# Sample attention of a hybrid decoder step: queries ordered by key head, scores in column halves, values against stationary weights

### Which function is being tuned?

```python
def nsa_attend(q, gates, pos_q, kc, vc, ksb, vsb, kw, vw, pos_w):     # per sample: 8 tokens
    s = einsum("bqgrd,bngd->bqgrn", q, kc) * scale                     # 127 compressed keys
    p_cmp = masked_softmax(s, m_cmp)
    o_cmp = einsum("bqgrn,bngd->bqgrd", p_cmp, vc)
    imp = cmp_to_sel(sum(p_cmp, axis=3), n_sel)                        # 33 blocks of 64 keys
    score = where(forced, inf, where(causal, imp, -inf))
    vals, idx = top_k(score, 16)
    kg, vg = ksb[bi, gi, idx], vsb[bi, gi, idx]
    p = masked_softmax(einsum("bqgrd,bqgksd->bqgrks", q, kg) * scale, m_sel)
    o_sel = einsum("bqgrks,bqgksd->bqgrd", p, vg)
    p = masked_softmax(einsum("bqgrd,bsgd->bqgrs", q, kw) * scale, m_win)   # window of 512 keys
    o_win = einsum("bqgrs,bsgd->bqgrd", p, vw)
    return gates[..., 0:1] * o_cmp + gates[..., 1:2] * o_sel + gates[..., 2:3] * o_win
...
return (o.reshape(B, T, ATT_W) * silu(z)) @ w_out
```

### Which lines change?

Rows are ordered key head, token, head of the group, where they were token, key head, head of the group. So the first two key heads own rows 0 to 63 and the other two rows 64 to 127, and each score matmul has 64 stationary columns and writes its own half of the rows of the bank. The weights, turned, become the stationary operand (32 columns of one key head), and the values move (64 columns): the three branches gather in three column ranges of one bank. The scale and gate are applied to these sums, which are then turned once (`turn_output`) and multiplied by the z gate (`gated_out`) two steps later. The mask of the selected blocks and the row minimum of the negated scores are one instruction. The loops over samples are unrolled, and the copies of queries and compressed values on GpSimd are gone. The mask of the window is built later on GpSimd, in four parts.

```diff
-        with eng.Fori(0, NB // 2 - 1) as it: ...
+        for b in range(NB + 1):
+            step(b, b % 2, scores=b < NB, output=b > 0)
...
# GpSimd
-        dst = qbd[h].rearrange("p b a (q g r) -> p b a q g r", q=TS, g=NKV)[:, :, gp, :, gp * 2 + g2, r]
+        dst = qbd[h].rearrange("p b a (g q r) -> p b a g q r", g=2, q=TS)[:, :, gp, g2, :, r]
...
# ScalarE: scores of the selected branch are negated
-        act.activation(v, v, ACT.Exp, bias=sst[:, 8 + n:9 + n], accum_out=sst[:, 10 + n:11 + n])
+        act.activation(v, v, ACT.Exp, bias=sst[:, 8 + n:9 + n], scale=(1.0, -1.0)[n], accum_out=sst[:, 10 + n:11 + n])
...
# VectorE
-        dve.tensor_scalar(parts[n], parts[n], sst[:, 14 + n:15 + n], None, ALU.mult).then_inc(e_scl, 1)
...
-        dve.scalar_tensor_tensor(p[:, k0:k0 + 512]..., pick..., -NEG, s_bank[n]..., ALU.mult, ALU.add).then_inc(e_ma, 1)
+        dve.tensor_tensor_reduce(p[:, k0:k0 + 512]..., s_bank[n]..., pick..., -1.0, BIG,
+                                 ALU.add, ALU.min, sst[:, 19 + n:20 + n]).then_inc(e_ma, 1)
...
-        ch.mark(dve.tensor_reduce(sst[:, 19 + n:20 + n], p[:, (n - 1) * 512:n * 512], AX, ALU.max, negate=True))
...
+        ch.link(dve.tensor_scalar(pick, pick, -NEG, None, ALU.mult))
...
+    def add_branches():
+        ch.link(dve.tensor_scalar(total, bank[5][:, 0:HD], sst[:, 14:15], None, ALU.mult))
+        ch.link(dve.scalar_tensor_tensor(total, bank[5][:, 2 * HD:3 * HD], sst[:, 15:16], total, ALU.mult, ALU.add))
+        dve.tensor_tensor(total, total, bank[5][:, HD:2 * HD], ALU.add).then_inc(e_on, 1)
+    def gated_out(b):
+        dve.wait_ge(e_ot, b + 1)
+        for g2 in range(2):
+            dve.tensor_tensor(oT[h, :, ...], bank[6][h, 0:P]..., zts[h, ...], ALU.mult).then_inc(e_oz, 1)
...
# TensorE
-        pe.wait_ge(e_scl, b * 2 - (1 if n < 2 else 0))
+        pe.wait_ge(e_ex, b * 2 - (1 if n < 2 else 0))
...
-        last = pe.matmul(bank[5 + g // 2][o:o + HD, 0:32]..., v[:, g * HD:(g + 1) * HD], rhs, ...)
+        last = pe.matmul(bank[5][32 * g:32 * g + 32, o:o + HD], pt[0:rows, n % 4, t * P + 32 * g:t * P + 32 * g + 32],
+                         v[:, g * HD:(g + 1) * HD], ...)
...
+    def turn_output(b):
+        pe.wait_ge(e_on, b + 1)
+        pe.wait_ge(e_oz, 2 * b)
+        for g2 in range(2):
+            last = pe.matmul(bank[6][g2 * HD:(g2 + 1) * HD, 0:P], out_sum[(b + 1) % 2], ident, start=True, stop=True)
...
-        last = pe.matmul(s_bank[n][:, :], qb[:, c, g], ktb[n % 2][:, g], start=g == 0, stop=g == 1)
+        last = pe.matmul(s_bank[n][g * HD:(g + 1) * HD, :], qbd[:, b, g], ktb[n % 2][:, g], start=True, stop=True)
```

More of the change, by code:

```diff
@@ L193, in build_program @@
         zts = at(195, 8 * 64).rearrange("p (m n) -> p m n", m=8)
-        qbd = at(197, NB * 256).rearrange("p (b g n) -> p b g n", b=NB, g=2)
+        qbd = at(197, NB * 128).rearrange("p (b g n) -> p b g n", b=NB, g=2)
         gs = at(205, NB * 3).rearrange("p (b j) -> p b j", b=NB)
@@ L221, in build_program @@
         pt = at(66, 4 * 512).rearrange("p (c n) -> p c n", c=4)
-        qb = at(35, 2 * 256).rearrange("p (c g n) -> p c g n", c=2, g=2)
-        vcb = at(188, 2 * 256).rearrange("p (c n) -> p c n", c=2)
+        out_sum = [at(k, HD) for k in (206, 206.25)]
         vn = at(190, 2 * 512).rearrange("p (c s n) -> p c s n", c=2, s=2)
@@ L229, in build_program @@
         w_o = at(124, 8 * DM).rearrange("p (m n) -> p m n", m=8)
-        gate_rows = nc.dram_tensor("gate_rows", (NB * TS, 48), F32, kind="Internal").ap()
+        gate_rows = nc.dram_tensor("gate_rows", (NB, NKV, TS, 3 * GRP), F32, kind="Internal").ap()
         s_bank = [bank[n] for n in (1, 2, 1, 2, 1)]
@@ L354, in build_program @@
         e_ex = sem("e_ex")
-        e_scl = sem("e_scl")
         e_pp = sem("e_pp")
@@ L360, in build_program @@
         e_oz = sem("e_oz")
+        e_on = sem("e_on")
+        e_ot = sem("e_ot")
         x1_ev = [sem(f"x1_ev{w}") for w in range(2)]
@@ L367, in build_program @@
         vp_in = [sem(f"vp_in{c}") for c in range(2)]
-        q_stage = sem("q_stage")
-        c_stage = sem("c_stage")
         w_o_in = sem("w_o_in")
@@ L436, in sample_product, with sample_order, staging_order @@
                           ).then_inc(ring_used, 1)
[L438 to L456, removed]
+        def sample_order(step):
+            for b in range(NB + 1):
+                step(b, b % 2, scores=b < NB, output=b > 0)
+        def staging_order(keys, values):
             keys(0, 0)
@@ L462, in staging_order @@
             keys(2, 0)
[L463 to L470, removed]
+            for b in range(3, NB):
+                keys(b, b % 2)
+                values(b - 1, 1 - b % 2)
+            values(NB - 1, (NB - 1) % 2)
         def residual(dve, ch, t, nh, product, freed):
@@ L585, in _ @@
             sp.wait_ge(g_ev, TT)
-            sp.dma_start(gate_rows, gates[0:64, 4].rearrange("p h j -> p (h j)")).then_inc(gr_out, 16)
-            sp.wait_ge(gr_out, 16)
-            sp.dma_start(gs, gate_rows.rearrange("(b q) (h j) -> (q h) b j", b=NB, j=3)).then_inc(gr_in, 16)
+            for g in range(NKV):
+                sp.dma_start(gate_rows[:, g], gates[0:64, 4, g * GRP:(g + 1) * GRP].rearrange("p r j -> p (r j)")).then_inc(gr_out, 16)
+            sp.wait_ge(gr_out, 64)
+            sp.dma_start(gs, gate_rows.rearrange("b g q (r j) -> (g q r) b j", j=3)).then_inc(gr_in, 16)
             sp.wait_ge(w2p_ev, 3)
@@ L595, in window_keys @@
             def window_keys(b, c):
-                sp.dma_start(wk[:, c, :, 0:256], cache_win[0, bass.ds(b, 1), :, 0].rearrange("o (n p) g d -> p (o n) (g d)", p=P)
+                sp.dma_start(wk[:, c, :, 0:256], cache_win[0, b:b + 1, :, 0].rearrange("o (n p) g d -> p (o n) (g d)", p=P)
                              ).then_inc(win_in[c], 16)
             def window_values(b, c):
-                sp.dma_start(wk[:, c, :, 256:512], cache_win[0, bass.ds(b, 1), :, 1].rearrange("o (n p) g d -> p (o n) (g d)", p=P)
+                sp.dma_start(wk[:, c, :, 256:512], cache_win[0, b:b + 1, :, 1].rearrange("o (n p) g d -> p (o n) (g d)", p=P)
                              ).then_inc(v_in[c], 16)
-                sp.dma_start(vn[0:TS, c, 0], kv_s[0, bass.ds(b, 1), :, 3].rearrange("o t g d -> (o t) (g d)")).then_inc(v_in[c], 16)
-                sp.dma_start(vn[0:TS, c, 1], win_s[0, bass.ds(b, 1), WIN - TS:WIN, 1].rearrange("o t g d -> (o t) (g d)")
+                sp.dma_start(vn[0:TS, c, 0], kv_s[0, b:b + 1, :, 3].rearrange("o t g d -> (o t) (g d)")).then_inc(v_in[c], 16)
+                sp.dma_start(vn[0:TS, c, 1], win_s[0, b:b + 1, WIN - TS:WIN, 1].rearrange("o t g d -> (o t) (g d)")
                              ).then_inc(v_in[c], 16)
@@ L607, in load_pages @@
                 for n in range(NPG):
-                    pg = sp.value_load(pages[0:1, bass.ds(b * NPG + n, 1)], min_val=0, max_val=cache_kv.shape[1] - 1)
+                    pg = sp.value_load(pages[0:1, b * NPG + n:b * NPG + n + 1], min_val=0, max_val=cache_kv.shape[1] - 1)
                     sp.dma_start(kv[:, c, n, 0:256],
@@ L618, in load_keys @@
             def load_keys(b, c):
-                if type(b) is int and b == 0:
+                if b == 0:
                     return
-                if type(b) is not int or b >= 2:
+                if b >= 2:
                     sp.wait_ge(e_tp, b * 5 - 5)
@@ L638, in _ @@
             sp.wait_ge(u_fo, 8)
-            staging_order(sp, load_keys, load_values)
+            staging_order(load_keys, load_values)
             sp.wait_ge(e_pv, NB - 1)
@@ L704, in _ @@
             pool.wait_ge(st_sum, 1)
-            for v, fill in ((tri, 0.0), (quad, 1.0), (wmask, 0.0), (cmask, 0.0), (cvalid, 1.0)):
+            for v, fill in ((tri, 0.0), (quad, 1.0), (cmask, 0.0), (cvalid, 1.0)):
                 ch.mark(pool.memset(v, fill))
@@ L709, in _ @@
             ch.mark(keep(q4, 0.0, [[-4, 32], [0, 4]], 0, 1))
-            ch.mark(keep(wmask, NEG, [[16, WIN + TS]], -1, -1))
             pool.wait_ge(pool_s, ch.base + ch.n)
@@ L713, in _ @@
             keep(q4, 0.0, [[4, 32], [0, 4]], 3, -1).then_inc(masks_ready, 1)
-            keep(wmask, NEG, [[-16, WIN + TS]], 16 * WIN, 1).then_inc(masks_ready, 1)
             keep(cmask, NEG, [[P, 4], [-STR, PC]], -(2 * STR - 1), 1).then_inc(masks_ready, 1)
@@ L722, in _ @@
                 pool.tensor_tensor(y[:, c], y[:, c], sz[:, c], ALU.mult).then_inc(yn_ready, 1)
+            ch.link(pool.memset(wmask, 0.0))
+            for g in range(NKV):
+                ch.link(keep(wmask[32 * g:32 * g + 32], NEG, [[4, WIN + TS]], -1, -1))
+            for g in range(NKV):
+                keep(wmask[32 * g:32 * g + 32], NEG, [[-4, WIN + TS]], 4 * WIN, 1).then_inc(masks_ready, 1)
+                pool.wait_ge(masks_ready, 4 + g + 1)
             pool.iota(quad_rows, [[2 - 32 * 64, 4], [-4 * 64, 8]], base=0, channel_multiplier=64).then_inc(row_parts, 1)
@@ L766, in _ @@
```

(107 more changed lines are left out.)

### What does the profiler show before the change?

One profiled execution on the slowest core, in us unless ns is written; L12 is line 12 of the kernel. 1 busy time (PEld: TensorE's weight loads), 2 busy tenths in 40 slices (PEclk: granted clock), 3 DMA queues, 4 the chain that ended last, 5 costly groups with the idle time before them and its releaser, 6 DMA issues.

```text
span 1545.8 us, 22202 instructions
## 1 busy us (share of the span) xinstructions
PE 1405.3 (91%) x7589; PEld 980.7 (63%) x7589; DVE 922.1 (60%) x1780; ACT 317.7 (21%) x769; POOL 597.0 (39%) x734
## 2 busy tenths in 40 slices
PE   3999999998979998898899999988888879999897
PEld 3777777776734457787744577775555556666642
DVE  0799999999697367878611100036666555555435
ACT  1222112111131001111100000123555433433200
POOL 0367566755551327887200000022555433333100
PEclk9999999999989999999999999976999989999799
DMA  5133232345413316555212543003000056664511
GB/s 160 45 91 91 70 82 75 91 124 228 106 52 137 109 50 172 168 170 153 105 44 64 158 103 67 13 13 102 2 2 1 12 197 201 205 197 137 147 42 47
DMA packets 154661, 155.98 MB, mean 101 GB/s; under 512 B 46630, under 2 KB 131081, under 8 KB 154377
## 3 DMA queue, kind: packets, MB, share of 16 engines
q1 hardware_dynamic: 134470, 99.79, 22.1%
q0 software_dynamic: 16384, 50.35, 10.7%
q10 hardware_dynamic: 3720, 4.73, 1.0%
HBM read 148.02 MB, written 16.38 MB: 106 GB/s over the span
## 4 chain that ended last, share of the span: by engine, by line
PE 54%; DVE 21%; POOL 10%; issue 8%; ACT 3%; DMA 2%; POOLq 0%; SPq 0%; DVEq 0%; ACTq 0%
DVE bank L1082 13%; POOL arena L735 9%; PE bank L1471 8%; PE bank L1638 8%; PE bank L425 5%; PE bank L1519 4%; PE bank L1862 4%; PE bank L1538 4%; PE bank L1789 3%; PE bank L1833 3%; PE bank L1718 2%; PE bank L1728 2%; PE bank L1810 2%; DMA arena<-in_x_sample_dram 1%; PE bank L1774 1%
## 5 line engine op out<-in xcount | busy, mean ns | idle before, releaser
L1471 PE MATMUL bank<-arena 128*128 128x288 f32 x1536 | 381.4, 408 | 8.1 <-DVE arena L1067 8.1
L1471 PEld LDWEIGHTS bank<-arena 128*128 128x128 f32 x1536 | 290.9, 191 | 86.7 <-issue 9.3
L1082 DVE SCALAR_TENSOR_TENSOR bank<-arena,bank 128x512 f32<-128x512 f32 x448 | 296.3, 749 | 0.0
L735 POOL DMA_INDIRECT arena<-in_cache_kv_dram,arena x128 | 155.8, 1217 | 114.6 <-PE bank L1541 44.5
L1638 PE MATMUL bank<-arena 128*128 128x288 f32 x512 | 124.4, 406 | 1.1 <-DVE arena L1222 1.1
L775 POOL TENSOR_TENSOR arena<-arena 128x128 f32<-128x128 f32 (+3 forms) x128 | 92.0, 719 | 75.6 <-DVE arena L1315 69.3
L1638 PEld LDWEIGHTS bank<-arena 128*128 128x128 f32 x512 | 97.4, 190 | 27.8 <-issue 1.2
L749 POOL MEMSET arena<- 128x1024 f32 x1 | 1.0, 951 | 288.3 <-ACT arena L966 288.3
L685 POOL TENSOR_TENSOR arena<-arena 128x248 f32<-128x248 f32 x128 | 81.9, 676 | 78.4 <-ACT arena L834 77.6
L797 POOL DMA_DIRECT2D arena<-in_cache_kv_dram x128 | 69.7, 545 | 100.0 <-issue 100.0
L1155 DVE STREAM_TRANSPOSE arena<-arena 128x1024 f32<-128x1024 f32 x64 | 73.9, 1211 | 36.0 <-DMA arena<-in_cache_kv_dram,arena 36.0
(11 more groups left out here) (247 smaller groups left out, 2053.6 us busy)
## 6 DMA issues: line engine op xcount, KB each, us to landing
arena<-in_conv_w_in_dram SPq DMA_DIRECT2D x48, 512.0 KB, 5.3
arena<-in_cache_kv_dram SPq DMA_DIRECT2D x128, 128.0 KB, 2.3
arena<-in_cache_kv_dram POOLq DMA_DIRECT2D x128, 128.0 KB, 2.9
arena<-in_nsa_w_in_dram SPq DMA_DIRECT2D x64, 128.0 KB, 2.3
arena<-in_cache_win_dram SPq DMA_DIRECT2D x16, 512.0 KB, 4.7
out_dram<-in_cache_win_dram SPq DMA_DIRECT2D x1, 8064.0 KB
arena<-in_nsa_w_in_dram SPq DMA_DIRECT2D x24, 256.0 KB, 3.6
arena<-in_conv_w_out_dram SPq DMA_DIRECT2D x16, 256.0 KB, 6.3
```

The source lines that it names most:

```text
L735: pool.indirect_dma_start(xc[b % 2][:, j, i], None, token_rows, bass.IndirectOffsetOnAxis(row_ids[:, col:col + 1], 0)).then_inc(xc_in[b % ...
L1082: ch.mark(dve.scalar_tensor_tensor(op if k == TAPS - 1 else part, src, w, part, ALU.mult, ALU.add))
L1471: last = pe.matmul(bank[pair + h][:, 0:HALF], w[:, k], xT[:, k, h * HALF:(h + 1) * HALF], start=k == 0, stop=k == KT - 1)
```

### How fast was the old version?

| | before |
|---|---|
| median of 3 runs | 1547.75 us (1547.16 to 1548.39) |
| the profiled execution's own time | 1547.41 us |
| its span in the trace | 1545.8 us |
| mean granted clock of TensorE | 0.961 |
| TensorE matmul busy | 1405.3 us (91%) |
| VectorE busy | 922.1 us (60%) |
| GpSimd busy | 597.0 us (39%) |
| ScalarE busy | 317.7 us (21%) |
| attention of the samples | from about 1231 to 1471 us of the span |

### What was expected?

TensorE was taken to set most of the 27.0 us sample period. Six full samples give 22 us, the second 2, the first 2.6, the tail 4: about 31 us less, so 1518 us, 1502 to 1538 in 8 of 10 cases.

### Did it help?

The edit saved 1.3% of the run time.

The changed kernel takes 1529.65 us (median of 4 runs, 1527.08 to 1530.71) against 1548.07 us before: the ratio is 0.9874, with a 95% interval of 0.986 to 0.9889. It is 18.4 us faster; 31 were forecast, and the time lies within the range. The profiled execution of the changed kernel took 1527.08 us, with a span of 1525.5 us and a mean granted clock of 0.956 (0.961 before).

The account below looks back on a forecast made before the run.

Parts of the forecast that it names:

- Two halves run side by side: Sample stage, scores on TensorE: a pair of column halves costs about 0.9 us instead of 1.7 to 1.9.
- The size of a clean sample: Sample stage, period 27.0 us: scores, values, VectorE savings and added work net 3.7 us less a sample.
- the fifth I guessed: Sample stage, values on TensorE: 32 instructions taking 1.05 us get a fifth shorter, 1.0 us a sample.
- The chain of block selection on VectorE: Compressed scores to selected blocks: about 7 us that stays, plus 0.3 us for the block-mask product and gated output.
- The first two samples: Start of the sample stage: the second sample gains 2 us, the first 2.6, its values loading after its keys are turned.
- The dropped scaling pass: VectorE loses a pass of 1.30 us, mostly where TensorE sets the pace; only the tail waits for it.
- Six full samples give 22 us: Sample stage: the net gain of 3.7 us a sample, over six full samples, gives 22 us.
- the way to a slower kernel: TensorE, less busy, loses its clock each sample: 13 us of chain work grows by 10, ending near 1595 us; slower 0.08.
- The tail, "4 net": End of the stage, which waits for maximum and scaling: 4 us gained, net of the added turn of the output.
- Unrolling "gives nothing": Loops over samples: unrolling gains nothing, as the samples are long straight blocks already.
- The row maxima in the mask's instruction: VectorE loses three row maxima of 0.68 us; the one-pass mask takes up to 0.73 plus reading its result, against 0.69.

### Why was the prediction right in its direction and 12 us too low?

The main cause of the measured outcome is the scores in column halves. With the scores alone put back to full width the changed kernel takes 1544.0 us instead of 1529.65, so they carry 14.4 of the 18.4 us; with matmuls that nobody reads holding the clock up through the six full samples, the kernel takes 1518.77 us with the halves and 1538.09 without, 19.3 more.

**Two halves run side by side: right.** From matmuls of the same shape in the output projection, some 0.22 us each, I took about 0.9 us for four score instructions. The changed trace has 1.01, against 1.72 to 1.91 before. The Trainium skill, in "TensorEngine Tiling (Array Packing)", section Key Properties, says that different tiles of the array can load weights and multiply in parallel; the trace agrees, with 1.01 us for what took 1.72.

**The size of a clean sample: right.** I forecast 3.7 us less a sample; where the clock stays up it is 3.6 (27.0 to 23.41). The terms shifted among themselves. The scores gave 2.7 where I had 3.0. The 32 instructions of the values fell from 1.05 to 0.58 us, more than the fifth I guessed, but TensorE now waits for copies of the weights by VectorE and ScalarE between them, so that all but the halves is worth 0.9 us a sample, with 0.7 forecast; none of it was put back alone but the scaling pass. The chain of block selection on VectorE grew from 7.0 to 7.3 us, as forecast. The first two samples, for which I had 4.6 us, gave 5.7.

**The dropped scaling pass: right for the samples.** I held that it lay mostly where TensorE sets the pace, and that only the tail waits for it. With a pass of the same length put back and waited for, the time is 1527.37 us, no different within the scatter. For the tail that run is no test: TensorE waited 1.19 us for the pass there, but the wait for the output weights hid it.

**The step that failed is "Six full samples give 22 us".** They gave 12.8 (163.7 us to 150.9). I had named the cause as the way to a slower kernel, and priced it as all or nothing: either the clock holds, or some 13 us of TensorE work a sample runs at the low level. What happened lies between. VectorE's selection did not shrink with TensorE's work (7.0 us before, 7.3 now), so what TensorE saved beside it became waiting: the wait for the copied weights at its end grew from 0.8 or 0.9 us to about 2.5. After this wait the granted clock fell to half for some 3 to 7 us in five of six samples, and the six lost 10.4 us together against 23.41 each; without that they would have given 23.2. The same wait left the clock up in the one other sample, so its length alone does not decide; why that sample escaped stays open. With the wait filled by matmuls without use the clock stayed at 1.00, every sample took 23.4 to 23.7 us, and the kernel took 1518.77 us, 10.9 less. That the gap and not the transfers of page values was the reason is shown by the same run, in which the DMA engines moved 203 GB/s over that stretch, against 200. The Trainium skill, in "TensorE: Matmul & The Clock Gate", Part 1, says that the clock is either full or half and that idling brings it down. The trace agrees: the slices read 1.00 or 0.50, and those between lie where it changes. The price of one such fall stood in the trace before: in its one sample that was 1.6 us longer, eight transposes took 1.90 us instead of 1.02 and four score instructions 2.41 instead of 1.72, behind a wait of 0.90 us at the same place.

**The tail, "4 net": right by accident.** It gave 3.4 us. The work of the last sample itself shrank much more: from the last scores to the end of the gating it takes some 17 us, where 25.5 passed before. The maximum and the scaling pass that I had named are 2.0 us of this (0.70 and 1.29 of the chain before). The rest I had not counted: the values, and the clock, which stood at half from about 1451 to 1474 before and from about 1435 to 1442 now. But the output weights may be loaded only once the values of the last sample but one have been used, and they need some 22 us from there. TensorE stood idle for 5.91 us ahead of the projection, 5.05 of them for these weights alone. With half of the weights loaded this wait was gone and the projection also ran 2.5 us faster, at a granted clock of 1.00 from its start, where the changed kernel has 0.54 over the first 6 us; that kernel took 1518.34 us.

**Unrolling "gives nothing".** No run tells this by itself. In the kernel before, the last full sample already stood outside the loop, and from 1418.82 to 1445.82 it took 27.0 us like those inside.

**The row maxima in the mask's instruction** were not put back alone. The one instruction takes 0.70 us of the chain for 512 columns, with the read of its result; before, mask and maximum took 0.70 and 0.68. The selection chain held one such maximum, between its two masks; it now holds there the gating, 0.44 us, and ahead of it a product of 0.19 us and a reduction of 0.16. That is how the chain grew although a maximum went.

### What carries over to other kernels?

When TensorE gets faster between waits that do not shrink, look at how long the longest wait becomes and what the trace shows of the clock behind such a wait; a forecast that adds up the saved instructions holds only as long as the clock does. Here a few matmuls without use in that wait gave 10.9 us beside the change's 18.4. And at the end of a stage ask what the next one needs that is loaded only when a buffer comes free: a shorter tail turns into waiting for it.

### What did the runs show of the hardware that was not expected?

- In the kernel before, waits of TensorE of 0.8 to 0.9 us, twice a sample, left the clock at full in five samples of six; a wait of 1.90 us (the changed kernel with its scores at full width) or about 2.5 us (the changed kernel) at the place of one of them was followed by the half clock in five of six. With the scores at full width TensorE was busier (122.7 against 113.6 us between 1277 and 1420), and yet the clock fell in as many samples.
- Four instructions in column halves with 512 columns take 1.01 us, not the half of 1.72, and not the 0.9 that the halves of the output projection gave; and two full-width instructions of 127 columns right behind them take 0.42 us instead of 0.22. I read this as a cost of some 0.15 to 0.2 us each time that the width changes (an estimate from these two differences; no run separates it from other causes).
- Thirty-two pairs of weight load and matmul with 32 stationary and 64 moving columns, in four groups of columns, took 0.58 us, 18 ns each, against 33 ns with 64 stationary and 32 moving columns in two groups.
